# A hybrid decoder layer: recurrence's small sums moved to GpSimd, statistics of the opening issued earlier

## Chip, cores, metric

One Trainium2 chip, eight cores, one program on each core, one batch element per core; no data is exchanged. The metric is device time of the slowest core in microseconds. TensorE (PE), VectorE (DVE), ScalarE (ACT) and GpSimd (POOL) each run their own instruction stream in order and wait on semaphores; SyncE (SP) issues most DMAs, POOL issues the loads of the weights.

## What is computed

Per batch element (2048 positions, width 2048): one pre-norm, one wide input projection, three branches, a gated merge, an output projection and a final norm.

```
h = rms_norm(x, norm); proj = h @ w_in
A: conv + silu on q,k; chunkwise mLSTM; per-head norm; * sigmoid(o) * silu(z)
B: c_q, c_kv = rms_norm(512-wide parts of proj); up-projections; rope; causal attention; * silu
C: cross-attention into 256 memory tokens (rms_norm(mem) @ w_mem_kv); * silu
x + (sum over branches of sigmoid(gate) * (branch @ w_br)) @ w_out, then rms_norm

mLSTM, one chunk:  b = cumsum(log f);  dmat[t,s] = b[t] - b[s] + i[s] for s <= t
  h = (w_inter * q C + (q k^T * exp(dmat)) v) / max(|den|, 1);   C = decay * C + k^T w_s v
```

## The kernel before

`dense_all` (line 1529) is one long stream of dense matmuls: `p0_gen`, `p1_gen`, `mid_gen`, `d_gen`. Three side generators (`sides`, line 1535) are woven into it by `side_step`: every unit of work yields its estimated TensorE time, and a side unit is emitted when the side's sum falls under a ratio (0.34 for the recurrence, `mlstm_gen`) times the dense sum. So the order of instructions on each engine is fixed when the program is built; at run time each engine goes through its list and waits.

**The opening, `p0_gen` (line 445).** 16 tiles of 128 positions. For each: SP loads x (1 MB, five buffers `xt`); `stats` takes ACT's sum of squares, a logarithm and an exponential (`rstd`); `write` is DVE's normalised copy `xb` (two buffers), and issues the next load; `trans` is 16 PE transposes in two halves, DVE copying the first half into `hT` and ACT the second. Then `c_unit` multiplies the tile with the 512 columns of c_kv (16 matmuls). The first four tiles go by `pair`, four matmuls at a time, since the weights `w` come in four pieces. `c_evac` takes the statistics of a 512-wide result and writes `c`; `settle` runs waiting evacuations and transposes of `c` (line 513). The memory tokens are tiles 16 and 17. A second pass does the same for c_q, and in it `trig_gen` computes the sines and cosines. DVE and ACT share the copies of the gain `gx`, which PE broadcasts from one row.

**The recurrence, `mlstm_gen` (line 1059).** 16 chunks of 128 positions, 4 heads. `P1e` (line 1120) builds the decay matrix `DT`: DVE adds the mask `Mneg` to the broadcast `B2`, ACT takes `EB = exp(B2)` and four exponentials (one per head, with a column of `At` as bias), POOL multiplies `q` with `EB` into `qe`. `P1s` scores into `PT`; `P1k` weighs keys into `kw`; `P1b` updates the state: DVE `Cf = Cf*decay + bk`, ACT casts it to `Cb`. `P2` multiplies with `qe`, `Cb`, `PT`; ACT copies to `hr` and sums squares. `P2n` (line 1179) is the normaliser on four numbers per row, `stm`: three operations and `rsqrt` (line 316, a bit-trick seed of two and three rounds of three operations), all on DVE; then POOL scales `hr` and multiplies the gate into `hmt`, which `tail` transposes one chunk later. The PSUM banks of the recurrence are a ring of six, those of the dense stream beside it a ring of two.

Of the kernel before, what the change touches and what calls it, by code (L numbers as in the profile page):

```python
# [9 lines left out]
I32 = mybir.dt.int32  # L10
# [207 lines left out]
def build():  # L218
# [59 lines left out]
    with contextlib.ExitStack() as es:  # L278
# [166 lines left out]
        def p0_gen():  # L445
# [3 lines left out]
            xbs = Ring(tiles("xb", 2, [128, D], BF16, top=True))  # L449
            junk = mem.alloc("junk", [128, D], BF16, top=True)  # L450
            gx = mem.alloc("gx", [128, D], F32, top=True)
            st = mem.alloc("st", [128, 36], F32, n=18, top=True)
            gcq = mem.alloc("gcq", [128, 512], F32, top=True)
            gckv = mem.alloc("gckv", [128, 512], F32, top=True)
            stc = mem.alloc("stc", [128, 64], F32, n=32, top=True)
            t16 = Ring(tiles("c16_", 3, [128, 512], BF16, top=True))
# [11 lines left out]
            def stats(i):  # L468
                if i in cur:
                    xt = cur[i]  # L470
                    act(junk[:], xt[:], AF.Square, [xt.r], [junk.r, st.rs[i]], scale=1.0 / math.sqrt(D), accum_out=st[:, 2 * i:2 * i + 1])
                    rstd(st[:, 2 * i + 1:2 * i + 2], st[:, 2 * i:2 * i + 1], st.rs[i])

            def write(i):
                if i in cur:
                    xt, xb = cur[i], xbs.next()
                    stt(xb[:], xt[:], st[:, 2 * i + 1:2 * i + 2], gx[:], ALU.mult, ALU.mult, [xt.r, st.rs[i], gx.r], [xb.r])
                    cur[i] = xb
                    load(i + NX)

            def trans(i):
                xb = cur.pop(i)
                for half in range(2):
                    bk, r_bk = TB.next()
                    bkb = b16(bk, 8)
                    for k in range(8):
                        kk = half * 8 + k
                        fw.op("pe", lambda e: e.transpose(out=bkb[:, k, :], in_=xb[:, kk * 128:(kk + 1) * 128], identity=identb[:]),  # L488
                              reads=[xb.r, RC], writes=[r_bk])
# [7 lines left out]
            pend, late = [], []  # L497

            def c_evac(which, t_, bk, r_bk):
                gb = gckv if which == 0 else gcq  # L500
                dT = P["ckvnT"] if which == 0 else P["cqnT"]
                c = 2 * (which * NT + t_)
                r_st = stc.rs[which * NT + t_]
                act(jc[:], bk[:, 0:512], AF.Square, [r_bk], [jc.r, r_st], scale=1.0 / math.sqrt(512.0), accum_out=stc[:, c:c + 1])
                rstd(stc[:, c + 1:c + 2], stc[:, c:c + 1], r_st)
                t = t16.next()
                stt(t[:], bk[:, 0:512], stc[:, c + 1:c + 2], gb[:], ALU.mult, ALU.mult, [r_bk, r_st, gb.r], [t.r])
# [9 lines left out]

            def settle():
                while pend:
                    pend.pop(0)()  # L520
                while late:
                    late.pop(0)()
                    if len(pend) > 2:
                        pend.pop(0)()

            def c_unit(which, t_, w):
                return tm_unit(w, 512, lambda kc: htile(kc, t_), [rh[t_]], lambda bk, r_bk: late.append(lambda: c_evac(which, t_, bk, r_bk)))
# [8 lines left out]
            fw.wait_res("pool", cur[0].r)  # L536
            w_load()
            w = wloaded["ckv"]
            for n in range(4):
                bk, r_bk = TB.next()  # L540
                mm(bk, r_bk, (slice(None), slice(0, 512)), onesf[0:1, :], grow[0:1, n * 512:(n + 1) * 512], True, True, [grow.r, RM])
                copy("act" if n % 2 else "dve", gx[:, n * 512:(n + 1) * 512], bk[:, 0:512], [r_bk], [], accs=[gx.r])
            bks = [DB.next() for _ in range(4)]
            for i in range(4):
                stats(i)
# [4 lines left out]
                for t_, j in {0: [(0, 0)], 1: [(1, 0), (0, 1), (1, 1)], 2: [(2, 0), (2, 1), (0, 2), (1, 2), (2, 2)], 3: [(3, 0), (3, 1), (3, 2)]}[i]:  # L550
                    pair(bks, w, t_, j)
                    yield 4 * MM
            stats(4)
            write(4)
            stats(5)
            for t_ in range(4):
                pair(bks, w, t_, 3)
                late.append(lambda t_=t_: c_evac(0, t_, *bks[t_]))
                yield 4 * MM
            for i in range(4, NT):  # L560
                stats(i + 2)
# [5 lines left out]
                if i == 10:  # L567
                    fw.wait_res("pool", rh[10])
                    w_load()
                if i > 4:  # L570
                    yield from c_unit(0, i - 1, w)
            mem.release(*xts, grow)
            P["memnT"] = mem.alloc("memnT", [128, 16, 256], BF16)
            settle()
# [5 lines left out]
            settle()  # L580
            bks = [DB.next() for _ in range(4)]
            for j in range(4):
                for t_ in range(4):
                    pair(bks, w, t_, j)
                    if j == 0 and t_ == 0:
                        settle()
                    yield 4 * MM
            for t_ in range(4):
                late.append(lambda t_=t_: c_evac(1, t_, *bks[t_]))
            xms = tiles("xm", 2, [128, D], F32, top=True)  # L590
            fw.dma("sp", gx[:], gm_d, writes=[gx.r])
            load(16, xms[0])
            load(17, xms[1])
            tg = trig_gen()
            next(tg)
            for t_ in range(4, NT):
                if t_ == 8:
                    stats(16)
                    write(16)
                elif t_ == 9:  # L600
                    trans(16)
                    stats(17)
                    write(17)
                elif t_ == 11:
                    trans(17)
                settle()
                yield from c_unit(1, t_, w)
                if t_ not in (8, 9):
                    for _ in range(2):
                        next(tg, None)  # L610
            w_done("cq")
            settle()
            for _ in tg:
                pass
            settle()
            mem.release(*xms, *xbs.items, junk, gx, st, gcq, gckv, stc, jc, *t16.items)
            trig_spread()


        def trig_gen():  # L620
# [32 lines left out]
            yield from wrap(ang[:])  # L653
            act(a_[:], ang[:], AF.Sin, [ang.r], [a_.r])
# [15 lines left out]
        def p1_gen():  # L670
            DB.items = banks[:]
            cqnT, ckvnT, cosT, sinT = P["cqnT"], P["ckvnT"], P["cos"], P["sin"]
# [386 lines left out]
        def mlstm_gen():  # L1059
# [160 lines left out]
            for c in range(16):  # L1220
                P2(c, 0)
                yield 0.67
                if c + 1 < 16:
                    P1s(c + 1)
                    yield 0.5
# [435 lines left out]
```

How the kernel before makes its waits and increments, by code:

```python
    def wait(self, e, key, val):  # L67
        if e == "pe" and key == "pe":
            return
        s = self.seen[e]
        if s.get(key, 0) >= val:
            return
        self.eng[e].wait_ge(self._semh(key), val)
        self.frozen[e] = None
        s[key] = val
        for k, v in self.snap.get((key, val), {}).items():
            if s.get(k, 0) < v:
                s[k] = v
# [40 lines left out]
    def op(self, e, fn, reads=(), writes=(), accs=()):  # L119
        self._deps(e, reads, writes, accs)
        ins = fn(self.eng[e])
        self.cnt[e] += 1
        ins.then_inc(self.sem[e], 1)
        self._mark(e, e, self.cnt[e], reads, writes, accs)
# [1 line left out]
    def dma(self, q, out, in_, reads=(), writes=(), accs=()):  # L126
        self._deps(q, reads, writes, accs)
        d = self.dq[q]
        i = d["i"]
        d["i"] = (i + 1) % len(d["sems"])
        key = (q, i)
        if d["vals"][i]:
            self.wait(q, key, d["vals"][i])
        ins = self.eng[q].dma_start(out=out, in_=in_)
        d["vals"][i] += 16
        ins.then_inc(d["sems"][i], 16)
        self._mark(q, key, d["vals"][i], reads, writes, accs)
```

## Time and profile before

| | |
|---|---|
| median of 3 runs | 2828.43 us (2826.03 to 3314.26) |
| profiled execution, its time | 2809.95 us |
| its span (first to last instruction, slowest core) | 2808.7 us |
| PE / DVE / ACT / POOL busy | 96% / 39% / 33% / 19% |
| chain that ended last, PE's share | 89% |

PE is busy almost throughout, so a microsecond is won only where PE now stands idle or runs at a low granted clock. The views that tell this are the table by stretches, the timeline with the idle time before each row and what ended it (in brackets), and the list of who waited for whom.

### The profile page before, as it was taken

Reading aid. Unit: us, or ns where it says so; the run is one execution under the profiler, and the core shown is the slowest. Engines: PE = TensorE matmul, PEld = TensorE weight load, DVE = VectorE, ACT = ScalarE, POOL = GpSimd, SP = SyncE. Lnnn points to the kernel's source line nnn. Section 1 sums busy time; section 2 is a strip of 40 time slices with the busy share of each in tenths; the row PEclk is TensorE's granted clock in tenths of the full one; section 3 lists DMA queues with packets and bytes.
Section 4 is the critical chain, followed back from the end, with each engine's and each line's share of the span. In section 5 each row is a group of like instructions: output and inputs, shape, how many; then the busy total and the mean of one; then the engine's idle time right before and its main releaser. Section 6 shows DMA issues by size and latency. Waiting matters only on the chain.

```text
span 2808.7 us, 41624 instructions; the slowest of 8 cores (2790.4 to 2808.7 us)
## 1 busy us (share of the span) xinstructions
PE 2703.5 (96%) x14037; PEld 1331.3 (47%) x14037; DVE 1097.6 (39%) x2011; ACT 924.2 (33%) x1808; POOL 533.7 (19%) x636
## 2 busy tenths in 40 slices
PE   6989999999999999989889999999999999999998
PEld 3544444674547544445445544444444444444443
DVE  4635466448584467355553411111111111110433
ACT  5532365436463456345443311111111111110211
POOL 0002200101201212244331032222222222221000
PEclk9999999999999999999999999999999999999999
DMA  7536724434325322546344754545475645556561
GB/s 229 144 87 155 219 62 102 98 84 102 80 62 132 83 57 60 114 126 165 98 104 137 190 79 76 79 76 78 73 168 76 110 74 76 79 79 127 195 206 77
DMA packets 140817, 310.26 MB, mean 110 GB/s; under 512 B 14337, under 2 KB 72513, under 8 KB 133441
## 3 DMA queue, kind: packets, MB, share of 16 engines
q0 software_dynamic: 42048, 134.27, 30.3%
q1 hardware_dynamic: 94530, 160.75, 17.9%
q10 hardware_dynamic: 4032, 12.58, 1.4%
q8 instruction: 117, 1.92, 0.3%
q14 instruction: 90, 0.74, 0.1%
HBM read 369.12 MB, written 72.68 MB: 157 GB/s over the span
## 4 chain that ended last, share of the span: by engine, by line
PE 89%; DMA 4%; ACT 3%; DVE 2%; issue 2%; SPq 0%; DVEq 0%; POOL 0%; ACTq 0%; POOLq 0%
PE bk L289 87%; DMA xo<-x 1%; PE bk L488 1%; DMA kr<-KRT 1%; DMA mv<-MV 1%; DMA cz<-CZ 1%; ACT junk L293 0%; DMA QNT<-ob 0%; ACT e L293 0%; DVE xb L309 0%; DMA mb<-BH 0%; SPq L134 0%; ACT L293 0%; DVE e L309 0%; ACT DT L293 0%
## 5 line engine op out<-in xcount | busy, mean ns | idle before, releaser
L289 PE MATMUL bk<-hT,wg 128*128 128x512 bf16 x3072 | 682.0, 380 | 0.0
L289 PE MATMUL bk<-w,hT 128*128 128x512 bf16 (+1 forms) x3072 | 604.6, 347 | 18.8 <-DVE e L309 4.1
L289 PE MATMUL bk<-hT,w 128*128 128x512 bf16 x2112 | 492.5, 381 | 3.4 <-ACT e L297 2.0
L289 PEld LDWEIGHTS bk<-hT,wg 128*128 128x128 bf16 x3072 | 300.9, 98 | 361.3 <-issue 1.6
L289 PEld LDWEIGHTS bk<-w,hT 128*128 128x128 bf16 x3072 | 298.6, 98 | 269.3 <-issue 33.7
L293 ACT ACTIVATE sh<-bk 128x512 f32<-128x512 f32 x184 | 109.9, 597 | 849.1 <-PE bk L289 849.1
L289 PE MATMUL bk<-hb,wb 128*128 128x512 bf16 x1536 | 346.7, 379 | 0.0
L289 PEld LDWEIGHTS bk<-hT,w 128*128 128x128 bf16 x2112 | 205.8, 98 | 234.6 <-issue 9.2
L309 DVE SCALAR_TENSOR_TENSOR tm<-sh,bk 128x512 f32<-128x512 f32 x124 | 85.3, 688 | 559.2 <-PE bk L289 559.2
L289 PEld LDWEIGHTS bk<-hb,wb 128*128 128x128 bf16 x1536 | 150.3, 98 | 181.0
L302 DVE TENSOR_TENSOR den<-den,Pa 128x512 f32<-128x512 f32 (+3 forms) x288 | 180.3, 626 | 119.3 <-ACT Pa L293 108.2
L289 PE MATMUL bk<-wo,mer 128*128 128x512 bf16 x1024 | 221.3, 379 | 1.0 <-DVE xo L309 1.0
L293 ACT ACTIVATE Pa<-bk 128x512 bf16<-128x512 f32 (+1 forms) x320 | 165.2, 532 | 163.3 <-PE bk L289 160.1
L309 DVE SCALAR_TENSOR_TENSOR y<-pre,cw,y 128x512 f32<-128x512 f32 x192 | 148.2, 772 | 41.0 <-ACT pre L297 25.0
L309 DVE SCALAR_TENSOR_TENSOR e<-e,bk 128x512 bf16<-128x512 f32 (+1 forms) x128 | 70.9, 554 | 226.9 <-ACT e L293 220.6
L289 PEld LDWEIGHTS bk<-wo,mer 128*128 128x128 bf16 x1024 | 100.1, 98 | 122.1 <-issue 1.5
L134 POOL DMA_DIRECT2D wg<-wGB x96 | 50.7, 529 | 504.4 <-PE bk L289 504.4
L309 DVE SCALAR_TENSOR_TENSOR acc<-sh,bk 128x512 f32<-128x512 f32 x60 | 41.3, 688 | 267.5 <-PE bk L289 267.5
L293 ACT ACTIVATE e<-bk 128x512 f32<-128x512 f32 x128 | 76.5, 598 | 160.9 <-PE bk L289 154.6
L302 POOL TENSOR_TENSOR loa<-den,hia 128x512 bf16<-128x512 f32 x32 | 37.0, 1155 | 450.4 <-DVE hia L299 450.4
L289 PE MATMUL bk<-qr,kr 128*128 128x512 bf16 (+1 forms) x320 | 111.3, 348 | 0.0
L289 PE MATMUL bk<-qn,kn 128*128 128x512 bf16 (+1 forms) x320 | 111.3, 348 | 0.0
(181 smaller groups left out, 2482.7 us busy)
## 6 DMA issues: line engine op xcount, KB each, us to landing
wg<-wGB POOLq DMA_DIRECT2D x96, 512.0 KB, 5.8
w<-wA POOLq DMA_DIRECT2D x48, 516.0 KB, 11.4
wb<-wGB POOLq DMA_DIRECT2D x96, 256.0 KB, 4.4
xt<-x SPq DMA_DIRECT2D x16, 1024.0 KB, 7.4
xo<-x SPq DMA_DIRECT2D x16, 1024.0 KB, 6.5
out<-xo SPq DMA_DIRECT2D x16, 1024.0 KB, 3.9
wo<-wOUT POOLq DMA_DIRECT2D x4, 2048.0 KB, 18.3
w<-wA POOLq DMA_DIRECT2D x16, 500.0 KB, 15.6
```

The lines of the kernel that those rows point to most:

```text
L134: ins = self.eng[q].dma_start(out=out, in_=in_)
L289: fw.op("pe", lambda e: e.matmul(bk[o] if not isinstance(o, bass.AP) else o, lhsT=lhsT, rhs=rhs, start=start, stop=stop), reads=reads, wri ...
L293: fw.op("act", lambda e: e.activation(out=out, in_=in_, func=func, **kw), reads=reads, writes=writes, accs=accs)
L302: fw.op(eng, lambda e: e.tensor_tensor(out=out, in0=in0, in1=in1, op=op), reads=reads, writes=writes, accs=accs)
L309: fw.op("dve", lambda e: e.scalar_tensor_tensor(out=out, in0=in0, scalar=sc, in1=in1, op0=op0, op1=op1), reads=reads, writes=writes, accs= ...
L488: fw.op("pe", lambda e: e.transpose(out=bkb[:, k, :], in_=xb[:, kk * 128:(kk + 1) * 128], identity=identb[:]), reads=[xb.r, RC], writes=[r ...
```

## The change

Two parts that share no instruction. In the recurrence, the normaliser's three operations and `rsqrt` go from DVE to POOL; `rsqrt` takes its seed in one operation in place of two and its rounds in four operations in place of three. The mask and the column of `At` are added to `B2` by two POOL operations (`P1d`, issued two chunks ahead), and one exponential over all four heads takes the place of four. The yields are spread otherwise, with the same sum per chunk.

In the opening, `step` issues the statistics of a tile one or two tiles ahead and, where a 512-wide result is waiting, takes one logarithm and one exponential for both. The `gx` copies and both `hT` copies of the first five tiles are DVE's; ACT does a small logarithm first. The first five `xb` are written in halves. The weights' load waits for the small `grow` row, not for the first tile. In the second pass the four-matmul prologue is gone, the memory tokens are loaded before it and normalised at units 3 and 5, the sines are taken in `p1_gen`, and the last evacuations too.

```diff
         def rsqrt(y, x, t, r):
-            V = lambda f: fw.op("dve", f, reads=[r], writes=[r])
-            xi, ti, yi = x.bitcast(I32), t.bitcast(I32), y.bitcast(I32)
-            V(lambda e: e.tensor_scalar(out=ti, in0=xi, scalar1=1, scalar2=None, op0=ALU.logical_shift_right))
-            V(lambda e: e.tensor_scalar(out=yi, in0=ti, scalar1=-1.0, scalar2=-550241825.0, op0=ALU.mult, op1=ALU.add))
+            xi, yi = x.bitcast(I32), y.bitcast(I32)
+            ts("pool", yi, xi, -0.5, -550241825.0, ALU.mult, ALU.add, [r], [r])
             for c in (3.0, 12.0, 768.0):
-                V(lambda e: e.tensor_tensor(out=t, in0=y, in1=y, op=ALU.mult))
-                V(lambda e: e.tensor_tensor(out=t, in0=t, in1=x, op=ALU.mult))
-                V(lambda e: e.scalar_tensor_tensor(out=y, in0=t, scalar=-c, in1=y, op0=ALU.add, op1=ALU.mult))
+                tt("pool", t, y, y, ALU.mult, [r], [r])
+                tt("pool", t, t, x, ALU.mult, [r], [r])
+                ts("pool", t, t, -c, None, ALU.add, None, [r], [r])
+                tt("pool", y, t, y, ALU.mult, [r], [r])
...
+            def step(x=None, c=None):
+                k = next(nk)
+                r = sj.rs[k]
+                cs = []
+                if x in cur:
+                    act(junk[:], cur[x][:], AF.Square, [cur[x].r], [junk.r, r], scale=1.0 / math.sqrt(D), accum_out=sj[:, 4 * k:4 * k + 1])
...
+                if c:
...
+                if cs:
+                    rstd(sj[:, 4 * k + 2 + cs[0]:4 * k + 3 + cs[-1]], sj[:, 4 * k + cs[0]:4 * k + 1 + cs[-1]], r)
+                return lambda: c and c_fin(which, t_, bk, r_bk, sj[:, 4 * k + 3:4 * k + 4], r)
...
-                        copy("act" if half else "dve", hTs[i // 8][:, hs, (i % 8) * 128:(i % 8 + 1) * 128], bkb, [r_bk], [], accs=[rh[i]])
+                        copy("act" if half and i > 4 else "dve", hTs[i // 8][:, hs, (i % 8) * 128:(i % 8 + 1) * 128], bkb, [r_bk], [], accs=[rh[i]])
...
-            fw.wait_res("pool", cur[0].r)
+            fw.wait_res("pool", grow.r)
...
-            for i in range(4):
-                stats(i)
+            act(sj[:, 188:189], onesf[:, 0:1], AF.Ln, [RM], [sj.rs[47]])
+            step(x=0)
+            for i in range(5):
+                step(x=i + 1)
                 write(i)
...
                 trans(i)
+                if i == 4:
+                    step(x=6)
+                    write(5)
...
                     pair(bks, w, t_, j)
+                    if j == 3:
+                        step(c=(0, t_) + bks[t_])()
...
+            for i in range(5, NT):
+                old = pend[:]
+                del pend[:]
...
+                fin = step(x=i + 2, c=done.pop(0) if done else None)
                 write(i + 1)
                 trans(i)
-                settle()
+                for f in old:
+                    f()
+                fin()
...
+            def P1d(c):
+                B2, DT = B2s[c % 3], DTs[c % 2]
+                Av = At[:].rearrange("p (h t) -> p h t", h=4)[:, :, c:c + 1].to_broadcast([128, 4, 128])
+                tt("pool", DT[:], B2[:], Mneg[:].unsqueeze(1).to_broadcast([128, 4, 128]), ALU.add, [B2.r, Mneg.r], [DT.r])
+                tt("pool", DT[:], DT[:], Av, ALU.add, [DT.r, At.r], [DT.r])
...
-                tt("dve", DT[:], B2[:], Mneg[:].unsqueeze(1).to_broadcast([128, 4, 128]), ALU.add, [B2.r, Mneg.r], [DT.r])
                 act(EB[:], B2[:], AF.Exp, [B2.r], [EB.r])
-                for h in range(4):
-                    act(DT[:, h, :], DT[:, h, :], AF.Exp, [DT.r, At.r], [DT.r], bias=At[:, h * 16 + c:h * 16 + c + 1], scale=1.0)
+                act(DT[:], DT[:], AF.Exp, [DT.r], [DT.r])
...
             for c in range(16):
+                if c + 2 < 16:
+                    P1d(c + 2)
                 P2(c, 0)
```

ACT at the start of the program, before (`st` holds the statistics of the tiles, `stc` those of the 512-wide results, `junk` and `jc` the squares).

```order
L297 COPY gx_67<-bk 128x512 x2
L293 ACTIVATE junk_66,st_68<-xt_12_59 128x2048
L293 ACTIVATE st_68<-st_68 128x1 x2
L297 COPY hT_8_50<-bk 128x8x128
L293 ACTIVATE junk_66,st_68<-xt_13_60 128x2048
L293 ACTIVATE st_68<-st_68 128x1 x2
L297 COPY hT_8_50<-bk 128x8x128
```

The same place now (`sj` takes the place of `st` and `stc`).

```order
L294 ACTIVATE sj_68<-onesf_47 128x1
L294 ACTIVATE junk_66,sj_68<-xt_12_59 128x2048
L294 ACTIVATE sj_68<-sj_68 128x1 x2
L294 ACTIVATE junk_66,sj_68<-xt_13_60 128x2048
L294 ACTIVATE sj_68<-sj_68 128x1 x2
L294 ACTIVATE junk_66,sj_68<-xt_14_61 128x2048
```

The copies are gone from ACT's list, so a tile's statistics no longer stand behind the `hT` copy of the tile ahead of it; seven statistics of tiles come before the first of a 512-wide result.

POOL in one chunk of the recurrence now; before, its list there was `hr`, `hmt`, `qe` alone, and the operations on `stm` and the first `DT` addition stood in DVE's list, between two pairs of `Cf`.

```order
L303 TENSOR_TENSOR DT_126_13266<-mb_120_13260,Mneg_13192 128x512
L303 TENSOR_TENSOR DT_126_13266<-DT_126_13266,At_13188 128x512
L303 TENSOR_TENSOR stm_138_13278<-hr_136_13276 128x4
L306 TENSOR_SCALAR stm_138_13278<-stm_138_13278 128x4
L303 TENSOR_TENSOR stm_138_13278<-stm_138_13278 128x4
L306 TENSOR_SCALAR stm_138_13278<-stm_138_13278 128x4
L303 TENSOR_TENSOR stm_138_13278<-stm_138_13278 128x4 x2
L307 TENSOR_SCALAR stm_138_13278<-stm_138_13278 128x4
...
L303 TENSOR_TENSOR hr_136_13276<-hr_136_13276,stm_138_13278 128x4x256
L303 TENSOR_TENSOR hmt_110_13250<-hr_136_13276,mg_118_13258 128x1024
L303 TENSOR_TENSOR qe_128_13268<-mq_112_13252,EB_123_13263 128x4x128 x2
```

Eighteen operations have joined POOL's list of a chunk: two on `DT` and sixteen on `stm`, the latter ahead of `hr`, `hmt` and `qe` of the same chunk.

## Rows read from the trace of the kernel before

**Rows 1.** Busy time by stretches: stretch, length, each engine's busy time, granted clock, DMA.

```profile
0.00:58.37 58.37, 35.01 (x185) 18.37 (x185) 23.28 (x21) 29.19 (x54) 2.80 (x10) 0.96 0.85 240
113.45:189.77 76.32, 62.93 (x352) 31.41 (x353) 33.30 (x55) 27.91 (x80) 1.05 (x2) 0.96 0.14 32
1195.00:1480.00 285.00, 249.79 (x1503) 133.08 (x1504) 157.60 (x425) 140.93 (x379) 109.16 (x80) 0.97 0.49 123
```

**Rows 2.** Timeline of the opening: start, length, instruction, idle before it.

```profile
4.79 7.16 PE L289 MATMUL bk<-grow,onesf 1*128 1x512 f32 x8 [4.79 <-DMA grow<-g_norm]
9.15 2.25 POOL L134 DMA_DIRECT2D w<-wA  x4 [7.74 <-DMA xt<-x]
17.80 1.87 PE L488 MATMUL bk<-identb,xb 128*128 128x128 bf16 x16 [5.85 <-DVE xb L309]
48.71 2.35 DVE L309 SCALAR_TENSOR_TENSOR xb<-xt,st,gx 128x2048 bf16<-128x2048 f32 x1 [0.44 <-ACT st L293]
51.88 0.60 ACT L293 ACTIVATE jc<-bk 128x512 bf16<-128x512 f32 x1
53.07 0.58 ACT L293 ACTIVATE jc<-bk 128x512 bf16<-128x512 f32 x1
54.23 0.59 PE L513 MATMUL bk<-identb,c 128*128 128x128 bf16 x4 [3.67 <-DVE c L309]
63.93 3.62 PE L289 MATMUL bk<-w,hT 128*128 128x512 bf16 x16
```

**Rows 3.** DMAs issued from 9 to 12 us: size of each, median time to landing.

```profile
w<-wA POOLq DMA_DIRECT2D x1, 500.0 KB, 29.2
```

**Rows 4.** Timeline of PE in the second pass of the opening.

```profile
155.02 1.86 PE L488 MATMUL bk<-identb,xb 128*128 128x128 bf16 x16 [7.24 <-DVE xb L309]
164.07 0.38 PE L513 MATMUL bk<-identb,c 128*128 128x128 bf16 x4 [2.01 <-DVE c L309]
189.55 0.38 PE L513 MATMUL bk<-identb,c 128*128 128x128 bf16 x4 [2.15 <-DVE c L309]
```

**Rows 5.** Timeline inside one chunk of the recurrence.

```profile
1333.73 0.17 DVE L302 TENSOR_TENSOR stm<-hr 128x4 f32<-128x4 f32 x1 [0.52 <-ACT hmt L293]
1337.35 1.08 DVE L309 SCALAR_TENSOR_TENSOR Cf<-Cf,EB,bk 128x257 f32<-128x257 f32 x2
1339.64 2.06 POOL L302 TENSOR_TENSOR hmt<-hr,mg 128x1024 bf16<-128x1024 f32 x1 [0.20 <-POOL hr L302]
```

**Rows 6.** Who waited for whom, 1195 to 1480 us: total, times, longest.

```profile
PE bk L289 <- DVE Cf L309: 9.2, 8, 3.1
PE bk L289 <- ACT hmt L293: 8.0, 8, 3.4
```

**Rows 7.** Instructions on one tile (`mb`, the broadcast `B2`): ns min/median/max, starts, forms.

```profile
L302 DVE TENSOR_TENSOR DT<-mb,Mneg x16: 684/687/2326, 1191.2 to 1459.6; 128x512 f32<-128x512 f32 x16
L293 ACT ACTIVATE EB<-mb x16: 617/626/630, 1191.2 to 1460.3; 128x512 f32<-128x512 f32 x16
```

**Rows 8.** Groups by form, 1195 to 1480 us: busy, mean ns, idle before.

```profile
L293 ACT ACTIVATE DT<-DT,At 128x128 f32<-128x128 f32 x60 | 23.9, 399 | 9.9 <-DVE DT L302 5.4 <-ACT DT L293 0.4
L302 POOL TENSOR_TENSOR qe<-mq,EB 128x512 bf16<-128x512 bf16 x30 | 36.0, 1200 | 5.5 <-ACT EB L293 3.4
L302 POOL TENSOR_TENSOR hmt<-hr,mg 128x1024 bf16<-128x1024 f32 x15 | 33.1, 2204 | 3.1 <-POOL hr L302 3.1
L302 POOL TENSOR_TENSOR hr<-hr,stm 128x1024 f32<-128x1024 f32 x15 | 28.4, 1893 | 147.0 <-DVE stm L325 147.0
L134 POOL DMA_DIRECT2D w<-wA x12 | 6.6, 567 | 0.0
L302 POOL TENSOR_TENSOR e<-e,gmg 128x256 bf16<-128x256 f32 x8 | 5.8, 726 | 23.9 <-DVE e L309 20.8 <-DVE stm L302 2.3 <-DVE Cf L299 0.8
```

**Rows 9.** Groups by form on POOL, the whole span.

```profile
L302 POOL TENSOR_TENSOR acc<-acc,tm 128x512 f32<-128x512 f32 x64 | 80.9, 1264 | 72.8 <-DVE tm L309 72.8
L851 POOL MEMSET e<- 128x4 bf16 x32 | 1.9, 106 | 2.5 <-DMA MV<-e 1.6 <-DMA MKT<-e 0.8
```

More of the change, by code:

```diff
@@ L2 @@
 import contextlib
+import itertools
 import numpy as np
@@ L516, in c_evac, with c_unit @@
                 pend.append(tr)
+            def c_unit(which, t_, w):
+                return tm_unit(w, 512, lambda kc: htile(kc, t_), [rh[t_]], lambda bk, r_bk: done.append((which, t_, bk, r_bk)))
             def settle():
[L519 to L527, printed above, removed]
+                old = pend[:]
+                del pend[:]
+                for f in old:
+                    f()
+                while done:
+                    step(c=done.pop(0))()
             def pair(bks, w, t_, j):
@@ L549, in p0_gen @@
                 trans(i)
[L550 removed]
+                if i == 4:
+                    step(x=6)
+                    write(5)
+                for t_, j in {0: [(0, 0)], 1: [(1, 0), (0, 1), (1, 1)], 2: [(2, 0), (2, 1), (0, 2), (1, 2), (2, 2)], 3: [(3, 0), (3, 1), (3, 2)], 4: [(t, 3) for t in range(4)]}[i]:
                     pair(bks, w, t_, j)
+                    if j == 3:
+                        step(c=(0, t_) + bks[t_])()
                     yield 4 * MM
[L553 to L561, printed above, removed]
+            for i in range(5, NT):
+                old = pend[:]
+                del pend[:]
+                if i == 5:
+                    pend.extend(old[2:])
+                    del old[2:]
+                fin = step(x=i + 2, c=done.pop(0) if done else None)
                 write(i + 1)
                 trans(i)
[L564 removed]
+                for f in old:
+                    f()
+                fin()
                 if i == 9:
                     fw.dma("sp", gcq[:], gcq_d, writes=[gcq.r])
[L567 to L568 removed]
+                    fw.wait_res("pool", rh[9])
                     w_load()
[L570 to L572 removed]
+                yield from c_unit(0, i - 1, w)
+            mem.release(*xts)
             P["memnT"] = mem.alloc("memnT", [128, 16, 256], BF16)
+            xms = tiles("xm", 2, [128, D], F32, top=True)
+            fw.dma("sp", gx[:], gm_d, writes=[gx.r])
+            load(16, xms[0])
+            load(17, xms[1])
             settle()
@@ L579, in p0_gen, with p0_end @@
             w = w_get("cq")
[L580 to L594, printed above, removed]
-            next(tg)
[L596 to L605, printed above, removed]
+            tg = P["tg"] = trig_gen()
+            next(tg)
+            for t_ in range(NT):
+                if t_ in (5, 7):
+                    trans(16 if t_ == 5 else 17)
                 settle()
+                if t_ in (3, 5):
+                    step(x=16 + t_ // 5)
+                    write(16 + t_ // 5)
                 yield from c_unit(1, t_, w)
-                if t_ not in (8, 9):
-                    for _ in range(2):
-                        next(tg, None)
+                if t_ not in (3, 5):
+                    next(tg)
             w_done("cq")
[L612 to L617, printed above, removed]
+            mem.release(*xms, *xbs.items, junk, gx)
+            def p0_end():
+                mem.release(gcq, gckv, sj, jc, *t16.items)
+            P["settle"], P["p0_end"] = settle, p0_end
         def trig_gen():
@@ L653, in trig_gen @@
             yield from wrap(ang[:])
+            while not P.get("sing"):
+                yield
             act(a_[:], ang[:], AF.Sin, [ang.r], [a_.r])
@@ L699, in p1_gen @@
                                        lambda bk, r_bk: part(o, cols, bk, r_bk, tb == 0), q=4)
+                    if hh == 0 and tb in (1, 3):
+                        P["settle"]()
+                if hh == 1:
+                    P["p0_end"]()
+                    P["sing"] = True
+                    for _ in P["tg"]:
+                        pass
+                    trig_spread()
+                    cosT, sinT = P["cos"], P["sin"]
+                    t1s = Ring(tiles("ro", 4, [128, 512], F32))
                 fw.dma("sp", KNT_d[hh * 128:(hh + 1) * 128, :], o[:], reads=[o.r], accs=[dr("KNT", hh)])
```

71 lines of the change are left out of this document (37 added, 34 removed).

## The prediction

> **What bounds the kernel now.** I read the page first: PE is busy 96% of the span and carries 89% of the chain of waits, so a change is worth what it takes from PE's idle time or from time at a low clock. The table by stretches then says where the two stages of the change lie and how much they can give [rows 1]. In the first 58.4 us PE works 35.0, in the second pass of the opening 62.9 of 76.3, in the recurrence 249.8 of 285. Then the timelines of these stretches [rows 2, 4, 5], for what ended each idle time, and the list of waits [rows 6] for who stands behind whom.
>
> In the opening the reader should see a chain over three engines. The first transposes start at 17.80, after DVE's copy, and the weights are issued at 9.15 because POOL waits for the first x tile [rows 2]. The last piece of the weights takes 29.2 us to land [rows 3]: issued about 1.7 us behind the first, it is there at about 40. The DMA engines are 85% busy until 58 us [rows 1], so this is also a story of transfers. PE waits 3.67 us for the first `c`, at 54.23, whose statistics ACT starts only at 51.88. The first `c_unit` that is followed by regular work starts at 63.93. In the second pass the long stall is 7.24 us before tile 16's transposes, then 2.01, and 2.15 at the end [rows 4].
>
> In the recurrence DVE spends 1333.73 to 1337.35 on the fourteen small `stm` operations, 3.62 us in which `Cf` waits [rows 5]; PE waited 9.2 us for `Cf` in all and 8.0 for ACT's `hmt` [rows 6]. POOL is busy 109 of 285 us [rows 1].
>
> **The change, part by part.** *Opening, first pass.* The weights go out when the `grow` row is there, 4.79 in place of 9.15 [rows 2], 4.4 us sooner; with the same 29.2 us the last piece lands at about 36. More x loads now compete with it, since buffers come free sooner, so it may also land at 40 as before. The first transposes are bound by DVE's four `gx` copies behind PE's broadcast, which ends at 11.95 [rows 2]; about 14 in place of 17.8, and PE then waits for weights anyway. What decides is the end of the chain. I go through it: tile 4's transposes at 39, the last sixteen `pair` matmuls until about 43.6; ACT takes tile 6's statistics ahead of the four of the 512-wide results (the new order) and ends them at about 43.5 if that tile lands at 41, an assumption that I make from the busy DMA engines; four times 1.19 (51.88 to 53.07 [rows 2]) gives 48.2; the fourth product 49.0; the next `xb` copy 2.35 [rows 2], 51.4; the `hT` copy behind it about 52.1. So the `c_unit` that started at 63.93 starts at about 53: **-11 us**. Bounds: -4 if weights and tiles land as before and the DVE chain follows whole; -16 if the first c statistics don't wait for tile 6. From there PE has a tile's work without idle time before and after the change, so joint roots are worth nothing: they shorten ACT, which PE does not wait for.
>
> *Opening, second pass.* 76.3 less 62.9 is 13.4 us of idle time, and a mean granted clock of 0.96 [rows 1] is 3 us of work lost. The statistics of tile 16 come at unit 3, two units ahead of its transposes, with no sines between on ACT; the end needs no last evacuation, since `p1_gen` starts with products that are ready. Nearly all of it goes: **-15 us** (bounds -11, if the two short waits stay, and -16). The sines move under `p1_gen`: ACT is away for a table load and three 512-wide evaluations, each about `EB`'s 0.626 [rows 7], while eight banks take PE's results; if that cover failed, PE would wait some 3 us. On SP's queue their stores and eight spreads stand ahead of the second key store; six `ob` buffers cover that. The c_q weights are issued one tile earlier, nobody waits for them.
>
> *Recurrence.* DVE loses the 3.62 us and one `DT` addition of 0.687 [rows 5, 7] per chunk, 69 us in sixteen chunks. ACT pays 0.626 in place of four times 0.399 [rows 7, 8], 1.0 us per chunk, at the chunk's end where `hm`, `hr` and `hmt` stand behind it. None of this is PE time by itself; it takes away waits, at most 285 less 249.8, 35 us, and what the mean clock of 0.97 costs, 8.5 us [rows 1].
>
> POOL pays. Two additions of 128x512 at 1.264 [rows 9], each with the gap of 0.20 that stands between dependent POOL operations [rows 5], make 2.9 us; `hr`, `hmt` and two `qe` were there: 1.893, 2.204, 2.4 and a gap [rows 8], 6.7. Sixteen operations on four columns have no row. From below: the memset of four columns, 0.106 [rows 9], and a gap, 0.31. From above: the 256-wide product, 0.726 [rows 8], and a gap, 0.93, since four columns cannot take longer than 256. A line through 256 columns (0.726) and 512 (1.264) meets zero at 0.19, so I take 0.39 with the gap; the line through 512 (1.264) and `hmt`'s 1024 (2.204) gives 0.52. At 0.39 a chunk costs 6.3 + 9.6, sixteen chunks 254, the eight products `e` 5.8 and the twelve weight issues 6.8 [rows 8]: **267 us of POOL in a stretch of 285**. POOL becomes the engine with the most to do, ahead of PE's 250. I give it 2 us for the start: 269, **-16 us**. At 0.31 POOL has 246, PE binds, and with a third of the 35 us left it is -24; at 0.52, 300 less some 6 us that POOL may lag at the end without being waited for, +9.
>
> The moved wait: POOL's first `stm` operation now waits for ACT's squares, as DVE's did (0.52 [rows 5]). Behind it in POOL's list stand `hr`, `hmt`, `qe` of chunk c+2, the next `DT` and the weights' loads. `qe` and `DT` are wanted a chunk later, the loads a block of 58 us (sixteen units of 3.62 [rows 2]) later, so a POOL that keeps pace is not felt. Only in the first chunks, where `e` products free the two `th` buffers, may ACT stand behind it; a few us, in the bounds.
>
> An addition of 128x512 takes POOL 1.264 [rows 9] and DVE 0.687 [rows 7], a factor of 1.84. The Trainium skill speaks against the move: "GPSIMD Engine Reference", section 4.1 (Engine selection), sends elementwise work to VectorE, GpSimd being about twice slower with two inputs; by its factor of 1.96 (section 3.1) the `DT` additions would cost an estimated 2.7 us more in the whole stage and the sum would be -39. The same section gives 4497 ns for 2048 columns at about 2.6 cycles each and 1.2 GHz, which leaves an estimate of 60 ns fixed; by it a small operation with its gap costs 0.26, POOL 233 us, PE binds, and the sum would be -50.
>
> *Sum.* -11 - 15 - 16 = -42 us. Against the profiled execution's own 2809.95 that is 2768. The runs shown have a median of 2828.43, 18.5 above it; with the same distance the time is **2786 us**, 1.5% less. A measurement of this kernel tells about 2% from no change, 57 us; the forecast is inside.
>
> **Rivals.** (1) *POOL's small operations cost more, and the recurrence is slower than before.* For it: the dependent chain of sixteen, 128 lanes with four columns each; against it: the memset's 0.106. The place is POOL's list in each chunk; `qe` and `DT` then come late and PE waits. It decides from where the stretch's loss eats the opening's 26 us: POOL at 285 + 26 + 6 = 317, a small operation at 0.59. At 0.65, 333 us, the loss is 42 and the time 2828 - 26 + 42 = 2844. Over 2% slower needs 0.81. Chance 0.14, of it 0.04 over 2%.
>
> (2) *PE stays the bound in the recurrence.* Small operations at 0.3 or less and the waits on `Cf` and `hmt` gone: 250 and 3 us of other waits, -32; with 28 from the opening, where tile 6 comes a little sooner, the time is 2768. For it: those waits are what rows 6 show; against: the sum of POOL at 0.39. Chance 0.22, most of it over 2% faster (under 2772).
>
> (3) *The opening is bound by transfers.* The weights land at 40, tiles 5 to 7 as before, and the first pass gives 4: 2793. For it: DMA engines 85% busy [rows 1]. Chance 0.14. That the first part does nothing at all is not a case of its own: the 7.24 us stall is gone by the order alone.
>
> **Numbers.** Forecast 0.50. Its own range, from the bounds -4 to -16, -11 to -16 and +9 to -24, taken not all at one end, is 2772 to 2812. For eight in ten I let go most of rival 1 and the far end of rival 2: 2766 to 2815. Faster by over 2%: 0.21, rival 2 and a little of the forecast; slower by over 2%: 0.04; within: 0.75.
>
> **What the profile would show.** Opening right: `c_unit` of tile 5 at about 53, no idle time over 2 us in the second pass, `p1_gen`'s first product 26 us earlier. Recurrence right: small POOL operations near 0.2 with gaps of 0.2, POOL about 90% busy or more over the stretch, PE's waits on `Cf` nearly gone. Wrong: POOL idle for half the stretch with PE busy throughout (rival 2), or PE waiting on POOL's `qe` (rival 1); weights landing at 40 (rival 3).

## The result, and the profile after

The changed kernel takes **2761.72 us** (median of 4 runs, 2759.5 to 2763.7). Against the runs of before that were made beside it, 2826.03 and 2828.43, the ratio is 0.977 (95% interval 0.9745 to 0.9792). Run again beside new runs of before, it took 2766.6 against 2811.25, ratio **0.9835** (0.9815 to 0.9855). Some executions of a program on eight cores are disturbed on one die, with a lower granted clock there; no time given here is of such a one, and the one trace that is (`root_twice`) is read on a core of the other die. In 27 later executions on three chips the kernel before took 2807.0 to 2813.6 us, as its profiled execution did (2809.95). So the change is worth 45 to 50 us, 1.6 to 1.8%; the other 17 us of the first comparison belong to its two runs of before, which no later run of before repeated.

The profiled execution took 2760.21 us, 49.7 less than before's. The stretches that answer to [rows 1] (the second is the second pass of the opening, which now begins and ends earlier; columns as there):

```profile
0.00:58.37 58.37, 41.08 (x223) 20.44 (x224) 33.99 (x37) 29.49 (x59) 2.81 (x10) 0.91 0.89 252
106.40:167.35 60.95, 59.96 (x345) 29.71 (x344) 32.60 (x55) 23.01 (x72) 1.05 (x2) 1.00 0.12 21
1165.00:1445.00 280.00, 254.49 (x1571) 139.31 (x1570) 113.72 (x200) 133.26 (x341) 200.68 (x373) 0.97 0.51 132
```

The reader sees the second pass full, at full clock, where 13.4 us were idle. In the recurrence POOL's busy time went from 109 to 201 us, and PE is busier than before, 91% of the stretch against 88. The timeline of the opening after, against [rows 2, 4]:

```profile
43.34 1.91 ACT L294 ACTIVATE junk<-xt 128x2048 bf16<-128x2048 f32 x1 [0.57 <-DMA xt<-x]
46.13 0.60 ACT L294 ACTIVATE jc<-bk 128x512 bf16<-128x512 f32 x1 [0.19 <-PE bk L503]
48.47 0.58 PE L524 MATMUL bk<-identb,c 128*128 128x128 bf16 x4 [2.04 <-DVE c L310]
49.95 5.94 PE L290 MATMUL bk<-w,hT 128*128 128x512 bf16 x16
57.07 3.62 PE L290 MATMUL bk<-w,hT 128*128 128x512 bf16 x16
167.35 1.89 PE L290 MATMUL bk<-ckvnT,w 128*128 128x512 bf16 x8
```

Tile 5's unit, the fifth row, starts at 57.07 (before 63.93). Tile 4's, the fourth, takes 5.94 us where 3.62 is usual: PE had idled 1.34, 2.04 and 0.51 us between 44 and 50, and the granted clock of that unit is 0.61:

```profile
49.95:55.89 5.94, 5.94 (x21) 2.27 (x20) 5.53 (x7) 5.57 (x10) 0.00 (x0) 0.61 0.45 161
```

The first product of `p1_gen`, the sixth row, starts at 167.35; that row read 189.77 before. The opening gives 22.4 us on the slowest cores. The cores lie some 3 us apart: by the medians of the eight, this product goes from 190.0 to 165.2, 24.7 us, and tile 5's unit from 62.7 to 55.9, 6.8 us.

In the recurrence, who made PE wait, 1195 to 1480 us, against [rows 6] (in all, times, longest):

```profile
PE bk L290 <- DMA mv<-MV: 21.0, 3, 16.7
PE bk L1212 <- POOL hmt L303: 2.2, 1, 2.2
PE bk L290 <- DVE kw L303: 0.8, 1, 0.8
PE bk L290 <- ACT hmt L294: 0.2, 1, 0.2
```

The waits for `Cf` (9.2) are gone and those for ACT's `hmt` (8.0) nearly so. One wait has grown in their place, that for the values `mv` of a chunk: 16.7 us at the longest and 21.0 in all, where before had one:

```profile
PE bk L289 <- DMA mv<-MV: 3.5, 1, 3.5
```

All eight cores now wait 12 to 21 us in all for `mv`. The timeline shows what led to it (POOL, SP's queue, PE):

```profile
1196.10 0.27 PE L290 MATMUL bk<-mv,kw 128*128 128x257 bf16 x1 [0.84 <-DVE kw L303]
1208.24 2.06 POOL L303 TENSOR_TENSOR hmt<-hr,mg 128x1024 bf16<-128x1024 f32 x1 [0.20 <-POOL hr L303]
1210.24 2.22 POOL L135 DMA_DIRECT2D w<-wA  x4
1210.38 0.32 SPq L135 DMA_DIRECT2D mg<-MG  x1
1212.01 1.50 SPq L135 DMA_DIRECT2D mv<-MV  x1
1233.31 0.37 PE L290 MATMUL bk<-mv,PT 128*128 128x257 bf16 x1 [16.72 <-DMA mv<-MV]
```

PE has read the buffer of `mv` at 1196. Its next load is queued on SP behind the load of the gate tile `mg`, which overwrites what POOL's last product `hmt` of the chunk reads, and POOL, which now has the normaliser in front of that product, ends it at 1210.3. The weights' 2 MB stand behind the same product in POOL's list. Both are set free together, and the smaller load goes second. The DMA view of 1211.5 to 1215 us (size, median us to landing), and the stretch behind the wait (columns as in [rows 1]):

```profile
mv<-MV SPq DMA_DIRECT2D x1, 258.0 KB, 21.2
```

```profile
1233.20:1240.00 6.80, 6.70 (x27) 3.53 (x28) 1.13 (x3) 1.98 (x7) 0.00 (x0) 0.57 0.91 335
```

The load took 21.2 us, and PE, after 16.7 us of idling, then works 6.8 us at a granted clock of 0.57, most of it at the lower of the two levels, 1.2 GHz.

POOL by form, 1165 to 1445 us, against [rows 8, 9] (busy, mean ns, idle before):

```profile
L303 POOL TENSOR_TENSOR stm<-stm 128x4 f32<-128x4 f32 x160 | 32.1, 201 | 23.4 <-POOL stm L303 0.2 <-POOL stm L307 0.2
L303 POOL TENSOR_TENSOR DT<-mb,Mneg 128x512 f32<-128x512 f32 x16 | 20.5, 1281 | 1.8 <-DMA mb<-BH 1.8
L303 POOL TENSOR_TENSOR DT<-DT,At 128x512 f32<-128x512 f32 x16 | 16.7, 1046 | 2.3
L303 POOL TENSOR_TENSOR stm<-hr 128x4 f32<-128x4 f32 x16 | 3.3, 207 | 25.5 <-ACT hmt L294 25.5
```

A product of two `stm` columns takes 0.20 us. The additions and the sixteen small operations of a chunk, first and last neighbours:

```profile
1338.09 1.27 POOL L303 TENSOR_TENSOR DT<-mb,Mneg 128x512 f32<-128x512 f32 x1
1339.50 1.04 POOL L303 TENSOR_TENSOR DT<-DT,At 128x512 f32<-128x512 f32 x1
1341.02 0.20 POOL L303 TENSOR_TENSOR stm<-hr 128x4 f32<-128x4 f32 x1 [0.48 <-ACT hmt L294]
1346.71 1.89 POOL L303 TENSOR_TENSOR hr<-hr,stm 128x1024 f32<-128x1024 f32 x1
```

From 1341.02 to 1346.71, 5.69 us for sixteen, 0.356 each with the gap; the forecast had 0.39. The additions take 2.45, to 1340.54; the forecast had 2.9.

### The profile page after: what moved, and what is told of

Read it like the earlier page. It is cut to its first block, busy times and chain, and to the rows that moved or that the text cites. A ratio compares the mean times of both kernels' runs of the same rounds, so it can differ in the third digit from the quotient of the medians.

```text
span 2758.8 us, 41611 instructions; the slowest of 8 cores (2741.0 to 2758.8 us)
## 1 busy us (share of the span) xinstructions
PE 2685.5 (97%) x14037; PEld 1327.2 (48%) x14037; DVE 1054.2 (38%) x1783; ACT 901.6 (33%) x1737; POOL 619.6 (22%) x924
## 4 chain that ended last, share of the span: by engine, by line
PE 88%; DMA 6%; POOL 2%; issue 1%; ACT 1%; DVE 1%; SPq 1%; POOLq 0%; DVEq 0%; ACTq 0%
PE bk L290 87%; DMA mv<-MV 2%; DMA xo<-x 1%; DMA xt<-x 1%; DMA cz<-CZ 1%; DMA maskf<-mask 1%; SPq L135 0%; POOL stm L303 0%; POOL hr L303 0%; DMA QNT<-ob 0%; PE bk L503 0%; POOL hmt L303 0%; DMA mb<-BH 0%; DVE xb L310 0%; ACT L294 0%
## 6 DMA issues: line engine op xcount, KB each, us to landing
w<-wA POOLq DMA_DIRECT2D x48, 516.0 KB, 12.3
```

## Experiments

Times are medians; ratios are against runs of before on the same chip (medians 2809.3 to 2811.3). The edits are to the changed kernel unless another is named.

**The two parts apart.** `opening_alone` has before's recurrence, `recurrence_alone` before's opening; each leaves out the other half of the diff above.

> The opening's part of the change alone; the recurrence as before. Theory (the parts add): the profiles of before and after place the first product of the per-head up-projections at 189.77 and 167.35 us, 22.4 apart, and one wait for x-derived data less behind it makes 24; so 2803 us against a before of 2827, and 2786 against the profiled 2810; recurrence as before with some 34 us of PE idle time. Rival (given back): work that starts 24 us earlier meets transfers or waits later on, and less than 15 us are left at the end. Rival (hidden extra): the timed runs fell by 65 us and the profiled ones by 50; if the other 15 come from the opening, this kernel is at 2787 or below.

> The recurrence's part alone; the opening as before. Theory (the parts add): 24 us less than before on profiles, 2803 against 2827, with one long wait of PE for mv in the first chunks as in the profile after (16.7 us), since nothing of the opening bears on it. Rival (the wait depends on where the weights' load falls): the load of 2 MB stands elsewhere against the chunk, the wait is gone, and the gain is about 40 us: 2787. Rival (the 15 us that only the timed runs show come from here): 2788.

2782.9 (one execution) and, for `recurrence_alone`, 2785.5, ratio 0.992 (0.990 to 0.993): 26 and 24 us. The parts add up to the whole, 50 against 45 to 50, and neither holds 15 us more; the first theory of each stands. `recurrence_alone` has the long wait for `mv` too, 16.9 us.

**The changed kernel again**, with no edit.

> The changed kernel itself, beside runs of the kernel before on the same chip. Six runs of before that were made with the last experiments took 2807 to 2810, like its profiled execution (2809.95); the two behind the ratio of 0.977 took 2826 and 2828. Theory (the place or hour of those two runs): before 2810, after 2760 to 2764, ratio 0.983, and the parts add: 26 us from the opening, 24 from the recurrence. Rival: before again at 2826 and after at 2760, a difference of 65 us of which the profiles show 50. Rival: after too is some us higher when before is at 2810 (2764 or more).

2766.6 against 2811.25. Before is where the first theory had it; the changed kernel lies 5 us above its first runs, in the last rival's range, and the ratio is as the first theory said.

**SP's queue.** `gate_later` issues the gate's load one normaliser later; `values_first` then moves the load of `mv` forward as well:

```diff
             def P2n(c):
+                if c > 0:
+                    loads_g(c + 1)
...
-                loads_g(c + 2)
```

```diff
+                loads_v(c + 2)
                 if c + 2 < 16:
                     P1e(c + 2)
...
-                loads_v(c + 2)
```

> The kernel after, with the load of the gate tile mg issued one normaliser later on SP's queue (ahead of the next normaliser, in place of behind its own), so that SP does not stand waiting for POOL's last product with the load of mv behind it. Theory (SP's queue): the wait of 16.7 us before 1233.20 is gone, and with it the stretch at a granted clock of 0.57 behind it (6.8 us, 2.9 lost): 15 to 20 us less than after, 2742 to 2747. Rival (POOL sets the pace): POOL is occupied 250 of 280 us with its gaps, and the long wait only let it catch up; PE then waits for POOL's qe or hmt in place of mv, and the gain is under 6 us: 2756 or more. Rival (transfers): mv is behind the weights' 2 MB either way; no gain, 2762.

> The kernel gate_later, with the load of mv issued ahead of the next exponentials' load of mb and of the store of hm, as soon as the state update of the chunk has read the buffer. In gate_later PE still waited 3.7 us for mv, at 1237.36 us, then worked at a low clock; that mv was issued at 1220.93 behind the store of hm and behind the weights' 2 MB. Theory (SP's queue): issued some 6 us sooner, there in time; the wait and the low clock behind it are gone: 5 us less than gate_later, 2740 to 2745. Rival (POOL sets the pace): POOL, occupied 252 us of a stage of some 280, is what is late next, and the time is that of gate_later, 2745 to 2750. Rival (the weights' load holds back all other transfers for 20 us): mv lands at the same time, 2745 to 2750, PE's wait as it was.

2748.7, ratio 0.978 (0.977 to 0.980), then 2746.0, ratio 0.9765 (0.975 to 0.978). PE's longest waits, 1165 to 1480 us, of `gate_later` and of `values_first`:

```profile
PE bk L290 <- DMA mv<-MV: 3.8, 1, 3.8
PE bk L1213 <- POOL hmt L303: 2.2, 1, 2.2
```

```profile
PE bk L290 <- DMA mv<-MV: 2.4, 2, 1.9
PE bk L1213 <- POOL hmt L303: 2.2, 1, 2.2
```

SP's waits for POOL's product, 1165 to 1480 us, before and in the changed kernel (2.8 in either of these two):

```profile
SPq L73 <- POOL hmt L302: 109.5, 14, 8.9
SPq L74 <- POOL hmt L303: 136.3, 14, 13.1
```

PE's 21.0 us of waiting for `mv` become 3.8, and some 15 us of time go with them by the ratios (13 against the first four runs, 18 against the later ones), the time lying 2 us above the theory's range: the theory of the queue holds, the rivals at 2756 and 2762 do not, and no other wait took the place. But SP stood behind that product for 109.5 us before the change too. The change adds 27 us in 14 waits, 1.9 each, about what sixteen operations on POOL take longer than fourteen on DVE (5.69 against 3.62). So the queue was held already, at little cost to PE (3.5 us). The freed load of `mv` also goes out ahead of the weights in `gate_later` (1206.56 against 1211.68); how much of the gain is the queue and how much the place ahead of the weights is not told apart. The second edit gave 2.7 of the 5 expected, too little to tell its theory from its rivals by the time; PE's wait did shrink.

**What in the recurrence pays.** Four kernels undo one piece each: `decay_on_dve`, `four_exponentials`, `normaliser_on_dve` (with the whole `rsqrt` of before) and `old_yields` (all six values of before). `normaliser_only` is `opening_alone` with only the normaliser on POOL, the last edit the other way round.

```diff
-                tt("pool", DT[:], B2[:], Mneg...
-                tt("pool", DT[:], DT[:], Av, ...
+                tt("dve", DT[:], B2[:], Mneg...
+                tt("dve", DT[:], DT[:], Av, ...
```

```diff
-                tt("pool", DT[:], DT[:], Av, ...
...
-                act(DT[:], DT[:], AF.Exp, [DT.r], [DT.r])
+                for h in range(4):
+                    act(DT[:, h, :], DT[:, h, :], AF.Exp, ..., bias=At[:, h * 16 + c:h * 16 + c + 1], scale=1.0)
```

```diff
-                        yield 0.35
+                        yield 0.25
...
```

```diff
-                tt("pool", sc[:, 4:8], hr[:, :, 256:257]...
+                tt("dve", sc[:, 4:8], hr[:, :, 256:257]...
...
```

> The kernel after, with the two additions of the decay matrix on DVE in place of POOL (0.687 each in place of 1.27 and 1.05); normaliser on POOL, one exponential. Theory (SP's queue): POOL's last product of each chunk comes 2.4 us sooner, PE still has long waits only for mv; the wait shrinks by about 5 us, since POOL is two chunks' additions earlier there, and DVE's 1.4 us per chunk are hidden: 2755 to 2762. Rival (POOL sets the pace): POOL loses 39 us of work in the stage, and the time falls by 10 us or more: under 2752. Rival (DVE's order counts): Cf waits for the additions as it did for the small operations, 1.4 us in each of sixteen chunks, and the time rises by 10 to 20 us: 2772 to 2782.

> The kernel after, with four exponentials with a bias per chunk as before, in place of POOL's second addition and one exponential. ACT has 1.0 us more in each chunk, POOL 1.2 less. Theory: PE waits for ACT's hmt again as before, 8.0 us in all, and a third of that comes back since the long wait for mv stays: 2760 to 2768. Rival (the one exponential was the gain): 2775 to 2785. Rival (POOL sets the pace): 19 us less on POOL, 2745 to 2752.

> The kernel after, with the normaliser's three operations and its root on DVE as before (fourteen small operations, 3.62 us per chunk there); decay sums on POOL, one exponential. Theory (SP's queue): POOL is 5.7 us per chunk lighter, its last product comes sooner, SP is free, the long wait for mv shrinks from 16.7 to under 8; Cf waits for DVE again and PE for Cf, 9 us in all: 2755 to 2765, no clear difference, since one cost takes the place of the other. Rival (the normaliser's move was the gain): 2775 to 2785, all of the recurrence's 24 us gone. Rival (the move was a loss): 2745.

> The kernel after with the yields of the recurrence as before, which sum to the same 4.04 per chunk: only the places where dense units stand between the recurrence's change. Theory (the normaliser alone pays): within 4 us of after, 2760 to 2768. Rival (the order pays, since Cf, ACT's cast and the next product stand nearer to each other at 0.25 than at 0.35): 2770 to 2780.

> The new opening, and of the recurrence's part only the normaliser on POOL: mask, four exponentials, order and yields as before. opening_alone took 2783, after 2763 to 2767; with the normaliser back on DVE after took 2771 to 2778, with the decay sums back on DVE or with four exponentials 2759 to 2766. Theory (the normaliser is the part that pays, the rest was worth nothing): 2763 to 2768. Rival (the order pays too: yields spread otherwise): half of the 18 us, 2772 to 2776. Rival (with ACT's and DVE's work as before the normaliser's move does nothing): 2780 or more.

| kernel | us | ratio to before |
|---|---|---|
| decay_on_dve | 2760.2 | 0.983 (0.982 to 0.985) |
| four_exponentials | 2760.9 | 0.982 (0.981 to 0.984) |
| old_yields | 2761.0 | 0.982 (0.981 to 0.984) |
| normaliser_on_dve | 2776.0 | 0.987 (0.986 to 0.989) |
| normaliser_only | 2762.3 | 0.983 (0.981 to 0.985) |

The normaliser's move alone brings what the whole part brings; beside it the other three pieces bring nothing measurable. Without it they bring some 7 us (`normaliser_on_dve` against `opening_alone`'s one execution). In `normaliser_on_dve` some 10 of the 24 us are lost, where I expected no clear difference (2755 to 2765); the time lies in the range of the rival that gave the gain to the normaliser. PE's longest waits there, 1165 to 1480 us:

```profile
PE bk L290 <- DMA mv<-MV: 12.5, 2, 10.1
PE bk L290 <- DVE Cf L310: 6.8, 5, 3.1
```

So the long wait for `mv` does not need the normaliser on POOL. SP waits 110.7 us for POOL's product there, hardly more than before; but that `mv` goes out at 1214.53, again 1.8 us behind the first of the weights (1212.76), and takes 21.0 us.

In `decay_on_dve` POOL has 26 us less of busy time and waits longer for ACT's squares (45.0 us against 25.5), and nothing gets faster:

```profile
POOL stm L303 <- ACT hmt L294: 45.0, 12, 15.7
```

**With the queue out of the way.** `normaliser_and_queue` is `normaliser_only` with the edits of `values_first` and `c_first` (below); `queue_alone` is `opening_alone` with those of `values_first`.

> normaliser_only (2761 to 2764) with the three later edits of order: mg loaded one normaliser later, mv ahead of mb, tile 6's statistics behind the four. So: of the recurrence's part the normaliser alone is on POOL; mask on DVE, four exponentials, old yields. c_first, which has all three edits and the whole recurrence's part, took 2740 to 2746. Theory (decay sums, one exponential and yields are worth nothing, whoever waits): 2740 to 2747. Rival (with the queue out of the way they count: POOL is 39 us lighter here, which was the tight engine): 2735 or less. Rival (with the queue out of the way they count the other way: DVE's addition and ACT's four exponentials are on PE's path again): 2750 to 2760.

> opening_alone (2783; the recurrence wholly as before, normaliser on DVE) with mg loaded one normaliser later and mv ahead of mb. Theory (SP's queue was held by POOL's last product, which comes late only once POOL has the normaliser; in the profile before PE waited 3.5 us for mv in all): 2778 to 2783, and the edits are worth something only together with the move. Rival (the edits are worth their 18 us without the move too): 2765 to 2768, and the move's own share is the smaller for it.

2754.8, ratio 0.980 (0.978 to 0.982), and 2781.2, ratio 0.990 (0.988 to 0.992). Two things follow. The queue's edits are worth 2 us, no more than the runs scatter, with the recurrence of before and, by the ratios, 20 with the whole new one; with the normaliser's move alone, 8 (`normaliser_only` to `normaliser_and_queue`, the later edit of the opening among them). So what they remove came with the recurrence's part, and not with the normaliser's move alone. And my theory on the other three pieces fell: beside `c_first`, 2743.3, they are worth 12 us together, and the last rival's range (2750 to 2760) holds the time. In `normaliser_and_queue` PE waits for ACT and DVE instead:

```profile
PE bk L290 <- ACT hr L298: 3.3, 2, 1.7
PE bk L290 <- ACT hmt L294: 2.2, 2, 1.8
PE bk L290 <- DVE PT L303: 1.7, 1, 1.7
```

All waits of PE from 1165 to 1480 us come to 13.6 us there and 7.9 in `c_first`, which places half of the 12. In the changed kernel a recurrence that ran faster only stood longer before `mv`: 12.3 us in all in `normaliser_only`, 21.0 in the whole change. That this hid the other pieces is argued from these waits.

**How near POOL is to being the bound.** `root_twice` is `values_first` with the root taken twice, to the same result.

```diff
                 rsqrt(sc[:, 8:12], sc[:, 4:8], sc[:, 12:16], sc.r)
+                rsqrt(sc[:, 8:12], sc[:, 4:8], sc[:, 12:16], sc.r)
```

> values_first with the root of the normaliser taken twice on POOL, which adds 13 small operations per chunk, in 16 chunks 75 us of POOL at 0.36 each with the gap. In values_first POOL is occupied 249 us and idle 9 between its first and last work of the stage, PE idle 6.5 in the whole stretch. Theory (PE binds, POOL just keeps pace): the slack is about 10 to 20 us, so 55 to 65 us more than values_first, 2801 to 2811. Rival (POOL set the pace already): 75 us more, 2821. Rival (POOL is far from the bound, its results are wanted late): under 30 us more, 2776 or less.

2811.9, ratio 1.001 (0.999 to 1.002): 66 us more (68 by the ratios) for 75 us of work, so POOL had some 7 to 9 us to spare in `values_first`, give or take 6. Now PE waits for POOL (1165 to 1550 us, core 3):

```profile
PE bk L1214 <- POOL hmt L303: 36.1, 11, 8.0
PE bk L290 <- POOL qe L303: 8.8, 5, 1.8
```

**The opening.** `c_first` is `values_first` with tile 6's statistics later; `weights_after_tile` is `c_first` with the old wait of the weights' load.

```diff
-                    step(x=6)
...
                     yield 4 * MM
+            step(x=6)
```

```diff
-            fw.wait_res("pool", grow.r)
+            fw.wait_res("pool", cur[0].r)
```

> values_first with the statistics of tile 6 behind the four statistics of the 512-wide results in ACT's list, in place of ahead of them. In the profile after, tile 6 landed at 43.26, its statistics ended at 45.94, the four took 46.13 to 50.81, and the first regular unit (tile 5) stood at 57.07 behind one that took 5.94 at the low clock. Theory (ACT's order decides): the four start at 43 to 44, the first transposes of c at 46, the unit behind them runs at full clock, tile 5's unit is at about 54.5, 2.5 us less: 2742 to 2744. Rival (tile 6 is late next): its xb ends 2.6 us later than now and takes the gain back, 2745 to 2747, unit at 57.

> c_first with the weights' load waiting for the first x tile again, as before. In the profile after, the weights went out at 3.91 in place of 9.15 and their last piece landed at 39.00 where about 40 is what the old issue gave; tiles 5 and 6 landed at 40.10 and 43.26. Theory (the opening's first 40 us are bound by transfers, the order of issue only shares them out): last piece at 40 to 42, tiles 1 to 3 some 2 us sooner, tile 5's unit within 1.5 us of c_first's 54.32. Rival (the early issue is worth what the step said, 4 us): tile 5's unit at 57 or later.

2743.3 (2739.7 to 2745.6), ratio **0.9756** (0.974 to 0.978), and 2749.7 (one execution). PE's timeline of `c_first`, then of `weights_after_tile`:

```profile
46.49 3.62 PE L290 MATMUL bk<-w,hT 128*128 128x512 bf16 x16
52.98 1.05 PE L503 MATMUL bk<-identb,xb 128*128 128x128 bf16 x16 [2.88 <-DVE hT L300]
54.32 1.89 PE L290 MATMUL bk<-w,hT 128*128 128x512 bf16 x8
```

```profile
22.50 1.87 PE L290 MATMUL bk<-w,hT 128*128 128x512 bf16 x4 [7.30 <-DMA w<-wA]
58.07 4.00 PE L290 MATMUL bk<-w,hT 128*128 128x512 bf16 x10
```

With the other order tile 4's unit takes 3.62 us, not 5.94, and tile 5's starts at 54.32, as expected, 2.75 sooner than in the changed kernel. These are the slowest cores; by the medians of the eight it starts at 54.2 against 55.7 in `values_first`, 1.5 sooner. Tile 6 is what is late next: PE idles 2.88 us for a copy that stands behind that tile's `xb` in DVE's list. The time itself fell by no more than the runs scatter. The early issue of the weights is worth 3.75 us there (4.0 by the medians), so my theory of transfers fell and the prediction's step stands: PE waits 7.3 us for the first piece without it. `c_first` beats both kernels, by 2.4% and 0.8%.

## Why the prediction was wrong

*The footing* is the step that put the number out of its range. The sum was 2768 against the profiled execution of before; the term "the same distance", 18.5 us added to reach the median, carried the two runs of before that nothing repeated: 27 later ones took 2807.0 to 2813.6. Without it the forecast is 2768 and the time 2760 to 2767. Where a profiled execution and two runs differ by more than the terms of the sum, the distance itself is an unknown, and I had taken it as fixed.

*Opening, second pass*, -15: 22.4 less 6.9 is 15.5 (17.9 by the medians of the cores). Right, with hardly an idle time left. *First pass*, -11: 6.9 were measured. My walk let tile 6 land at 41, and it landed at 43.26; and it left out tile 4's own unit, which ran at the low clock. `c_first` wins 1.5 to 2.75 of the missing 4.1 by ACT's order alone. The weights were all there at 39.0, near rival 3's 40 and not at the sum's 36, yet their earlier first pieces were worth 3.75 us, and rival 3's gain of 4 for the whole pass was too low.

*Recurrence*, -16: 24 were measured. POOL was priced at 267 us. Sixteen by sixteen small operations at 0.356 in place of 0.39 are 9 us less, and additions at 2.45 per chunk in place of 2.9 are 7: 251, about PE's 250, and not 267. PE stayed the bound: rival 2, which I gave 0.22, had that and the waits on `Cf` and `hmt`, but not the price (0.3 or less) nor a POOL idle half the time, and rival 1's price of 0.59 is far off. The Trainium skill's "GPSIMD Engine Reference", section 3.1, by whose figures I had estimated 0.26 for a small operation with its gap, gives 0.1 too little; the trace does not agree. The Trainium skill's "GPSIMD Engine Reference", section 4.1 (Engine selection), sends elementwise work to VectorE: POOL is indeed the slower for it here (5.69 us against 3.62 for the normaliser), yet the normaliser's move pays, and for the additions the time is the same on either engine (`decay_on_dve`).

*The moved wait* is the step that failed in kind. I wrote down what stands behind POOL's first operation in POOL's own list and called a late POOL "a few us". I did not follow POOL's last product into SP's queue, where the gate's load waits for it and `mv` behind that; SP's 109.5 us of waiting were in the trace of before. With the faster recurrence this cost 16.7 us and the low clock behind it: 24 us were measured, and the queue's edits win up to 20 more. That 24 is also the value that I gave for POOL at 0.31 is chance: it is a larger gain less a grown wait.

What stays open is why before's two first runs stood 17 us higher, and why the time of `opening_alone` fell by 26 us where the traces place 22.4 to 24.7.

## What to carry to other kernels

When an engine gets more work, list not only what is behind it in its own list, but which DMA queue waits for its last read, and what stands behind that load. SP's queue, waiting for a free buffer, held back every later load here; issue such a load when the buffer is surely free. Ask it of the kernel before as well: a queue that was held there cost PE little here until the rest got faster. Undo the pieces of a change one by one both with and without the largest wait, since pieces that seem worth nothing can be hidden by it.

## What the runs showed of the hardware

A load of 258 KB that went out 1.8 us behind the first of four loads of the weights (2 MB) took 21.2 us to land, against a median of 6.2 for thirteen such loads (1195 to 1450 us):

```profile
mv<-MV SPq DMA_DIRECT2D x13, 258.0 KB, 6.2
```

In the same burst two loads of nearly that size went out 0.1 and 0.9 us behind the first of the weights:

```profile
mg<-MG SPq DMA_DIRECT2D x1, 256.0 KB, 4.0
mb<-BH SPq DMA_DIRECT2D x1, 256.0 KB, 12.8
```

A chain of dependent GpSimd operations on four columns costs 0.356 us a step, of which about 0.15 is the gap. On 128x512, adding one column per head, spread over 128, took 1.05 us; adding the 128x128 mask, repeated for four heads, took 1.28.

In `decay_on_dve` an addition of 128x512 took DVE 0.69 us while POOL was idle or at its small operations, and up to 2.37 while POOL worked on a wide product. The two additions took 1.09 and 1.18 on average, not the 0.687 expected, which is the median [rows 7] (with a maximum of 2.33). One at either price, and POOL's product beside the first:

```profile
1332.76 2.27 POOL L303 TENSOR_TENSOR hmt<-hr,mg 128x1024 bf16<-128x1024 f32 x1 [0.20 <-POOL hr L303]
1333.21 2.37 DVE L303 TENSOR_TENSOR DT<-DT,At 128x512 f32<-128x512 f32 x1
1345.55 0.69 DVE L303 TENSOR_TENSOR DT<-DT,At 128x512 f32<-128x512 f32 x1
```
